# First convolution tap of k and v on ScalarE, and one v tap a step later

## The diff under test

Tap 0 of k and v of heads 1 to 3 becomes an ACTIVATE of ScalarE (Copy with a per-partition scale), placed after the evacuation of t1 at `level2a` (k) and after the evacuation and `widen` at `level4a` (v). VectorE's list drops those taps, and begins with tap 1 at the same steps; the second of its v taps moves from `level4a` to `level4c`, behind the two q taps there, and `level5a` has one v tap instead of two. Head 0 and all q taps stay on VectorE.

```diff
-TAPS = {"level2a": "kk", "level2c": "k", "level3a": "k", "level4a": "vv", "level4c": "qq", "level5a": "vvqq"}
+TAPS = {"level2a": "k", "level2c": "k", "level3a": "k", "level4a": "v", "level4c": "qqv", "level5a": "vqq"}
+FIRST_TAPS = {"level2a": "k", "level4a": "v"}
...
-                engine.tensor_scalar(y, src, w, None, ALU.mult).then_inc(done, 1)
+                if kind != "q" and h:
+                    engine.activation(y, src, ACT.Copy, scale=w).then_inc(done, 1)
+                else:
+                    engine.tensor_scalar(y, src, w, None, ALU.mult).then_inc(done, 1)
             else:
                 engine.wait_ge(done, n)
                 engine.scalar_tensor_tensor(y, src, w, y, ALU.mult, ALU.add).then_inc(done, 1)
...
+                        if step in FIRST_TAPS and h + 1 < HEADS:
+                            conv_tap(act, FIRST_TAPS[step], h + 1, 0)
                         if step == GATES_AT and h + 1 == HEADS:
...
-            taken = {}
+            taken = {(kind, h): 1 for kind in "kv" for h in range(1, HEADS)}
```

## The program it belongs to

```python
def causal_dwconv(x, w):                 # w: 4 taps
    xp = jnp.pad(x, ((0, 0), (k_width - 1, 0), (0, 0)))
    y = xp[:, 0:t_len] * w[0]
    for i in range(1, k_width):
        y = y + xp[:, i:i + t_len] * w[i]
    return y

h = rmsnorm(x, norm1_w)
proj = h @ w_in
qkv = silu(causal_dwconv(proj[..., :c_q], conv_w))
q, k, v = split(qkv)                     # q and k are l2-normalised per head
# gated DeltaNet: chunks of 64 tokens, a triangular solve per chunk,
# then a chain of state updates from chunk to chunk
o_a = gated_deltanet(q, k, v, z, beta, decay)
o_b = multiscale_pool(proj[..., c_a:])
x = x + concat(o_a, o_b) @ w_out
up = causal_dwconv(rmsnorm(x, norm2_w) @ w_up, ffn_conv_w) + ffn_conv_b
x = x + (silu(gate) * val) @ w_down
return rmsnorm(x, final_norm_w)
```

## Baseline

| | |
|---|---|
| time before | 447.53 us |
| the profiled execution's own time | 431.92 us |
| its span (slowest core, core 6) | 430.0 us; the 8 cores 423.0 to 430.0 |
| busy: TensorE, VectorE, ScalarE, GpSimd | 87%, 59%, 41%, 35% |
| chain that ended last, by engine | TensorE 64%, VectorE 18%, ScalarE 5%, issue 5%, DMA 4% |
| taps 1 to 3 of k and v, VectorE L409, with 12 of q | x24 of k and v, median 1283 ns |
| tap 0 of k and v, VectorE L406 | x8, 741 to 1074 ns, median 754 ns |
| ScalarE copy of 128x1024, L887 | x22, mean 1041 ns |
| granted clock of TensorE, core 6 | 0.952 |

### Profiler output for the unedited kernel

How to read it: one execution, slowest core, us unless ns; L and a number is a source line. 1 busy time by engine, 2 the same in 40 slices (tenths; PEclk the granted TensorE clock), 3 DMA queues, 4 the chain that set the end, 5 groups by cost and what they waited for, 6 DMA issues and landing times.

```text
span 430.0 us, 8286 instructions; the slowest of 8 cores (423.0 to 430.0 us)
## 1 busy us (share of the span) xinstructions
PE 372.6 (87%) x3314; PEld 321.7 (75%) x3314; DVE 255.7 (59%) x570; ACT 175.6 (41%) x305; POOL 150.0 (35%) x179
## 2 busy tenths in 40 slices
PE   0799994989898969989969877799799999999992
PEld 0547763767787658877769866789799999999991
DVE  6897995586956785848558544443253434433433
ACT  2873363145611562311715205230365444454443
POOL 9122458642508232800031042000044554444550
PEclk9899998699999997999969999699999999999998
DMA  7831100102800021000022221059979999999201
GB/s 199 309 124 51 50 2 0 51 2 96 279 19 2 2 99 49 2 2 2 2 80 68 99 100 50 4 150 317 353 254 317 323 313 324 321 316 329 112 0 49
DMA packets 13029, 56.07 MB, mean 130 GB/s; under 512 B 1728, under 2 KB 3008, under 8 KB 9920
## 3 DMA queue, kind: packets, MB, share of 16 engines
q1 hardware_dynamic: 12704, 55.40, 38.4%
q10 hardware_dynamic: 288, 0.16, 0.3%
HBM read 55.03 MB, written 0.52 MB: 129 GB/s over the span
## 4 chain that ended last, share of the span: by engine, by line
PE 64%; DVE 18%; ACT 5%; issue 5%; DMA 4%; POOL 2%; SPq 0%; DVEq 0%; POOLq 0%; ACTq 0%
PE ps L1746 18%; PE ps L1442 15%; PE ps L1558 3%; DVE kv L409 3%; DMA big<-in_xT 3%; DVE rstd_row L974 2%; PE ps L1341 2%; PE ps L1343 2%; PE ps L1342 2%; PE ps L1391 2%; PE ps L1459 2%; PE ps L1528 2%; PE ps L1405 2%; PE ps L1398 2%; PE ps L1383 2%
## 5 line engine op out<-in xcount | busy, mean ns | idle before, releaser
L647 POOL TENSOR_TENSOR slab_lo<-ring,slab_hi 128x1024 fp32r<-128x1024 f32 x22 | 52.0, 2364 | 99.8 <-ACT slab_hi L887 99.8
L1746 PEld LDWEIGHTS ps<-kv,ring 128*128 128x128 f32 x704 | 82.1, 190 | 2.6 <-issue 0.8
L1746 PE MATMUL ps<-kv,ring 128*128 128x130 f32 x704 | 82.4, 275 | 0.6 <-DVE kv L1293 0.6
L1306 DVE SCALAR_TENSOR_TENSOR raw<-ps,cols,raw 128x128 f32<-128x128 f32 x88 | 30.9, 351 | 54.5 <-ACT raw L897 52.8
L1442 PE MATMUL ps<-xw_hi,slab_hi 128*128 128x512 f32 (+1 forms) x120 | 49.8, 415 | 0.0
L1442 PE MATMUL ps<-xw_lo,slab_hi 128*128 128x512 f32 (+1 forms) x120 | 48.6, 405 | 0.0
L1442 PE MATMUL ps<-xw_hi,slab_lo 128*128 128x512 f32 (+1 forms) x120 | 48.5, 404 | 0.0
L547 POOL TENSOR_TENSOR gam<-gam,beta_m 128x256 f32<-128x256 f32 x16 | 13.2, 856 | 66.8 <-ACT gam L752 66.8
L897 ACT ACTIVATE raw<-ps,cols 128x128 f32<-128x128 f32 x44 | 20.1, 457 | 34.6 <-PE ps L1746 34.6
L409 DVE SCALAR_TENSOR_TENSOR kv<-raw,cols,kv 128x1023 f32<-128x1023 f32 (+2 forms) x24 | 33.3, 1387 | 0.4
L1442 PE MATMUL ps<-xwn,stage 128*128 128x146 f32 x176 | 27.1, 303 | 2.1 <-DMA stage<-in_w_in 2.1
(11 more groups left out here) (291 smaller groups left out, 766.6 us busy)
## 6 DMA issues: line engine op xcount, KB each, us to landing
ring<-in_w_up SPq DMA_DIRECT2D x22, 1024.0 KB, 7.5
ring<-in_w_down SPq DMA_DIRECT2D x22, 512.0 KB, 8.5
stage<-in_w_in SPq DMA_DIRECT2D x20, 512.0 KB, 3.6
big<-in_xT SPq DMA_DIRECT2D x8, 512.0 KB, 12.4
big<-in_w_out SPq DMA_DIRECT2D x1, 2560.0 KB, 14.1
big<-in_w_out SPq DMA_DIRECT2D x1, 1536.0 KB, 9.8
xwn<-in_xT SPq DMA_DIRECT2D x1, 520.0 KB, 3.7
inv_rhs<-in_final_norm_w SPq DMA_DIRECT2D x1, 512.0 KB, 24.1
```

The source lines that it names most:

```text
L647: pool_.tensor_tensor(down_lo[:, g % 2, :], ring_down(g), down_hi[:, g % 2, :].bitcast(F32), ALU.subtract)\
L1306: dve.scalar_tensor_tensor(y, bank(up_bank(g, e))[:, LEAD - tap:WIN - tap], cols[:, c + LEAD - tap:c + LEAD - tap + 1], y, ALU.mult, ALU.add)\
L1746: last = pe.matmul(bank(up_bank(g, e))[:, 0:WIN], ring_up(g)[:, e, k, :], h2[:, k, :], start=(k == 0), stop=(k == KT - 1))
```

## Measured

The change makes the kernel slower: 454.83 us, the median of 11 runs (440.58 to 460.28), against 446.06 us before, the median of 10 (431.35 to 449.55).

A forecast was written before the change was run, and what follows sets the result against it. Alternating TensorE and VectorE waits bound the head passes; three times about 1.9 us standing plus 3 x 1.28, minus 2 x 1.3 to 1.6, gave +6.5 us, taken as +5.5: 453 us, range 446.5 to 459.5.

The forecast's parts named there:

- The k tap is free: At level2a, ScalarE's first k tap would end near 139.2 against VectorE's 138.96: no gain, 0.2 us at most either way.
- Standing at level4a: VectorE stands still 2.4 us for ScalarE's v tap, behind evacuation and four widening copies; about 1.9 us in each of three passes.
- Tap 2 at level4c: The v tap moved to level4c adds 1.28 us ahead of v_new, for which TensorE already idles 3.96 us; three times.
- What level5a gives back: Level5a, with one v tap less, gives back 1.3 to 1.6 us where its taps are on the chain, likely two of three passes.
- Absorbed by fills: Over the whole kernel, fills absorb some of the summed +6.5 us, so +5.5 was taken.

## Review

### Why the prediction was right, and which of its steps failed

It held in direction and range: slower, 453 us in a range of 446.5 to 459.5, measured 454.83 us. The size was too small. The sum behind it was +6.5 us, taken as +5.5; the medians moved by 8.8 us, and the mean of the cores at full clock by 11.3. That 453 comes so near to 454.83 is in part luck: it was added to 447.53 us, the median of two runs, and over ten runs the kernel before takes 446.06.

**The main cause.** Two costs of like size, both paid in the three head passes that prepare a next head. With both first taps on ScalarE and the v taps otherwise left in place, the cores at full clock took 432.0 us against 425.5; with all taps on VectorE and only tap 2 of v moved forward, 431.1 us; with both, 436.8 us. The first is VectorE standing still for ScalarE's v tap at level4a, 3.40 us in the first two passes and 2.90 in the third (core 4). The second is a tap in front of v_new, the small result for which TensorE already waits (in the first pass, which has no v_new step, in front of inv_lhs).

**The k tap is free** (said: no gain, 0.2 us either way at level2a). Right over the whole kernel: with only the k tap on ScalarE it took 446.02 us beside 447.14. By pass, as the mean of the eight cores of one trace each, the first was 0.5 us shorter, the second 0.5 longer.

**Standing at level4a** (said: VectorE 2.4 us late at its second tap, about 1.9 us a pass behind the widening update's idle time). Right. In the second pass of core 4 the second tap began 0.1 us after the start of ScalarE's evacuation before, and 2.7 us after it with the change. From VectorE's own evacuation (raw<-ps) in front of the v tap to the widening update core 4 took 4.86 us before and 6.65 after in the first pass, 5.08 and 6.91 in the second: +1.8 us. The three passes were put at 5.7 us; with both taps on ScalarE and nothing moved the cores lost 6.5 us. That it is the wait and not ScalarE's load was shown by a copy of the tap that ScalarE makes and nobody reads: ratio 0.9992.

**Tap 2 at level4c** (said: 1.28 us in front of v_new). The mechanism was right, the size too small: the tap took 1.74 us there after the change, and with the move alone TensorE's waits for v_new grew from 3.97 and 3.50 us to 5.68 and 5.16. The same operation took 1.28 us at level5a in the second pass before. At level4c GpSimd is at work beside it. In the eight traces and on all their cores, taps 1 to 3 of k and v ran 1536 times: the 1078 with no GpSimd instruction beside them all took 1.27 to 1.29 us, and of the 458 beside one, 444 took longer, up to 2.15 us. The Trainium skill, page "SBUF — State Buffer", section "Who interferes with whom", says that a VectorE instruction with two inputs in SBUF contends with a GpSimd instruction that reads SBUF; the tap has two such inputs, and the traces agree. No run took GpSimd's work away, so the reason for the 0.46 us rests on this count and not on an experiment.

**What level5a gives back** (said: 1.3 to 1.6 us in two of three passes, since its taps were on the chain of waits in the third). This is the step that failed: level5a gave TensorE back 0.3 us in the third pass and nothing in the second, and the move alone, which was to cost about 0.9 us net (3 x 1.28 less 2 x 1.3 to 1.6), cost 5.6 us. VectorE did get through sooner. The timeline of the second pass before, on core 4, at the end of level5a:

```profile
172.28 1.05 PE L1664 MATMUL ps<-t,inv_lhs 128*128 128x128 f32 x8
172.71 0.69 DVE L1109 TENSOR_TENSOR lmat<-lmat,gam 128x512 f32<-128x512 f32 x1
...
173.32 0.44 DVE L1243 COPY_PREDICATED inv<-m_level,ps 128x256 f32<-128x256 int16 x1
```

VectorE took up the update 1.04 us after the eight products that it needs had begun; with tap 2 moved alone it waited for them and began 0.65 us after. That is 0.4 us sooner, and in the third pass it was 1.2 us sooner (1.88 and 0.65 us). But TensorE had not been waiting for that update. It has its fill matmuls to do there, and waits for VectorE only behind them, at the next inv_lhs. That wait in the third pass of core 4, first before, then with tap 2 moved alone:

```profile
233.66 0.41 PE L1383 MATMUL ps<-ident,inv 128*128 128x128 f32 x2 [0.42 <-DVE inv_lhs L1172]
...
237.96 0.41 PE L1383 MATMUL ps<-ident,inv 128*128 128x128 f32 x2 [0.16 <-DVE inv_lhs L1172]
```

It shrank from 0.42 to 0.16 us, and in the second pass it was 0.16 us in both kernels. The chain of waits named VectorE's tap because VectorE came last there, by 0.26 us. In the first pass the wait fell from 0.88 to 0.16 us, but TensorE lost more than that at a lower clock (see below). The test: with tap 2 behind v_new and out of level5a just the same, the third pass was as long as without the move (0.1 us less on the mean of eight cores), and the whole kernel 0.5% slower (1.0048).

**Absorbed by fills** (said: about 1 us of the sum). Nothing of the kind was seen. The fill matmuls stand at fixed places in TensorE's order, behind the waits, and were done later.

**Not in the sum: the clock.** On core 4 TensorE idled 2.48 us and then 2.85 us in the first pass after the change, and its granted clock, 1.00 in 112 to 120 us before, was 0.62. The 16 products of k took 3.62 us instead of 1.95, nearly twice as long, as at 1.2 GHz instead of 2.4. From the second inv_lhs to the next update of the inverse it took 7.56 us, and 5.0 us on the five cores whose clock was 1.00 in 112 to 120 us: about 2.6 us for the clock in this stretch (an estimate from these two). Cores 0, 4 and 5, with the lower clock there, had a first pass longer by 4.5 to 5.2 us than before, cores 1, 2, 6 and 7 by 1.8 to 2.8. Over the three passes of core 4 the granted clock went from 0.97, 0.94 and 0.94 to 0.93, 0.92 and 0.91, and the same matmuls kept TensorE busy 2.9 us longer; the other 10.0 us of its 12.9 are idle time. So the clock made the loss bigger and did not make it. Each part of the change alone also cost the first pass clock (0.86 to 0.93 in 100 to 112 us on cores 4 and 5, 1.00 before).

Still open is why the slowest core grew by less (9.8 us) than the mean (12.0 us) beyond the one clock dip of core 6, why only 2.3 of 3.9 us came back when the v tap ran ahead of the widening copies, and what slows the small operations of VectorE ahead of the later v_new.

### What to carry to other kernels

An operation may go to an idle engine without loss only if that engine reaches it before its consumer would have: look at what stands ahead of it in the other queue, since here 0.75 us spared cost a wait of 3.40. A move within one queue is not neutral either: ahead of a small result that the bottleneck waits for, it is passed on in full, and behind it the same tap cost 0.9 us in one pass and nothing in another, where it had cost 2.0 and 1.9. Before counting a gain on the chain of waits, look how long the bottleneck itself waits for the engine that becomes faster; here VectorE came 1.2 us sooner and TensorE, which had waited 0.42 us, gained 0.26.

### What the runs showed of the hardware that was not expected

- ScalarE's 128x1024 copy took 1.14 to 1.15 us with a scale column of SBUF (L408) and 1.05 us without (L667). The Trainium skill, page "ScalarE: Activation LUTs", section "What ACT_TABLE_LOAD costs", puts each per-partition operand at about 93 ns; the trace agrees, with 0.1 us.
- TensorE's granted clock differed between cores of the same execution in the same stretch: after the change, in 228 to 240 us, it was from 0.60 (core 4) to 0.84 (core 7). The cores are not at quite the same step there (these two are 5.2 us apart by the end of the third pass), so a part of that is their place in the program.
- One and the same VectorE tap took 1.28 us alone and up to 2.15 us with a GpSimd instruction beside it.
